# Attention sums read from the PSUM banks, and the recurrent decay squared by VectorE, in a four-layer hybrid decoder

**Profile.** How to read it: one execution, slowest core, us unless ns; L and a number is a source line. 1 busy time by engine, 2 the same in 40 slices (tenths; PEclk the granted TensorE clock), 3 DMA queues, 4 the chain that set the end, 5 groups by cost and what they waited for, 6 DMA issues and landing times.

```text
span 4086.6 us, 58496 instructions; the slowest of 8 cores (4065.0 to 4086.6 us)
## 1 busy us (share of the span) xinstructions
PE 3540.4 (87%) x19864; PEld 1814.4 (44%) x19864; DVE 1980.4 (48%) x3482; ACT 1772.2 (43%) x2889; POOL 216.3 (5%) x274
## 2 busy tenths in 40 slices
PE   6768879999877888999976888999987688899975
PEld 3335434554434444555433543455443344455533
DVE  4652464444663365444566246444366436544444
ACT  4766731112574772111367574111257587211121
POOL 1001000000001000000000100000000000000000
PEclk7889989999988899999988999999998899999986
DMA  8013133322413123223321312333231212323211
GB/s 201 11 17 48 54 78 37 42 37 52 89 16 40 34 65 63 37 37 42 82 43 16 52 54 65 47 40 39 37 104 21 37 36 69 59 37 42 37 31 58
DMA packets 228011, 204.92 MB, mean 50 GB/s; under 512 B 18108, under 2 KB 212156, under 8 KB 223628
## 3 DMA queue, kind: packets, MB, share of 16 engines
q0 software_dynamic: 200640, 97.07, 19.8%
q1 hardware_dynamic: 24204, 70.29, 5.5%
q10 hardware_dynamic: 2880, 33.82, 2.4%
HBM read 238.11 MB, written 43.20 MB: 69 GB/s over the span
## 4 chain that ended last, share of the span: by engine, by line
PE 71%; DVE 10%; ACT 8%; issue 6%; DMA 4%; SPq 0%; DVEq 0%; ACTq 0%
PE ps L911 22%; PE ps L875 21%; PE ps L808 5%; PE ps L687 5%; PE ps L857 4%; PE ps L833 4%; DMA HID<-ZT 3%; PE ps L784 3%; PE ps L740 3%; ACT ARENA L1136 2%; DVE ZT L1200 2%; PE ps L647 1%; DVE ARENA L1234 1%; DMA ARENA<-hin 1%; DVE MR L1396 1%
## 5 line engine op out<-in xcount | busy, mean ns | idle before, releaser
L911 PE MATMUL ps<-HID,WBA 128*128 128x512 bf16 (+2 forms) x5120 | 907.2, 340 | 10.7 <-DVE HID L1333 7.3
L875 PE MATMUL ps<-ZT,WBA 128*128 128x512 bf16 (+2 forms) x5120 | 905.5, 339 | 12.5 <-DVE ZT L1200 12.5
L1114 ACT ACTIVATE ARENA<-ps 128x512 f32<-128x512 f32 (+2 forms) x640 | 318.9, 515 | 1331.2 <-PE ps L875 1324.7
L911 PEld LDWEIGHTS ps<-HID,WBA 128*128 128x128 bf16 x5120 | 468.5, 98 | 446.7 <-issue 20.7
L875 PEld LDWEIGHTS ps<-ZT,WBA 128*128 128x128 bf16 x5120 | 466.6, 98 | 448.4 <-issue 24.7
L1136 ACT ACTIVATE ARENA<-ps 128x768 bf16<-128x768 f32 (+5 forms) x768 | 569.6, 780 | 159.0 <-PE ps L808 88.3
L1333 DVE TENSOR_TENSOR HID<-ARENA 128x512 bf16<-128x512 f32 (+2 forms) x640 | 367.4, 588 | 533.3 <-ACT ARENA L1114 533.3
L1382 DVE TENSOR_TENSOR HQ<-ps,HQ 128x512 f32<-128x512 f32 (+2 forms) x640 | 367.2, 586 | 508.7 <-PE ps L911 507.7
L808 PE MATMUL ps<-HQ 70*128 70x144 bf16 (+5 forms) x1792 | 404.2, 312 | 117.1 <-ACT ARENA L1136 107.0
L740 PE MATMUL ps<-ZT,WBA 128*128 128x512 bf16 (+2 forms) x1280 | 292.7, 387 | 131.4 <-ACT HQ L1021 129.5
L833 PE MATMUL ps<-ARENA,HID 128*128 128x144 bf16 (+5 forms) x1792 | 389.3, 312 | 10.3 <-DVE ZT L1343 10.3
(11 more groups left out here) (114 smaller groups left out, 2814.3 us busy)
## 6 DMA issues: line engine op xcount, KB each, us to landing
WBA<-w_up POOLq DMA_DIRECT2D x64, 512.0 KB, 6.1
WBA<-w_dn POOLq DMA_DIRECT2D x64, 512.0 KB, 5.4
hsp<-HQ SPq DMA_DIRECT2D x12, 2048.0 KB, 7.0
HQ<-hsp ACTq DMA_DIRECT2D x12, 2048.0 KB, 9.1
WBA<-w_in POOLq DMA_DIRECT2D x40, 512.0 KB, 7.9
HID<-ZT SPq DMA_DIRECT2D x96, 128.0 KB, 2.4
ARENA<-hin SPq DMA_DIRECT2D x16, 512.0 KB, 5.6
WBA<-w_out POOLq DMA_DIRECT2D x16, 512.0 KB, 11.0
```

The costliest lines, as they stand in the source:

```text
L875: x = mm_(PS[k % 4][:, 0:n], lhsT=w[:, kc, mm * 128:mm * 128 + 128], rhs=ZT[:, kc, t0:t0 + n], start=(kc == 0), stop=(kc == 7))
L911: x = mm_(PS[4 + k % 4][:, 0:n], lhsT=w[:, kc, mm * 128:mm * 128 + 128], rhs=HID[:, kc, t0:t0 + n], start=(kc == 0), stop=(kc == 7))
L1114: act_(out=RL[k % 4][:, 0:n], in_=PS[k % 4][:, 0:n], func=AF.Relu).then_inc(*KUA.up((l, g, u, mm, ti)))
```

**Timings so far.**

| | us |
|---|---|
| median of 3 runs | 4084.7 |
| lowest, highest | 4083.47, 4358.67 |
| the profiled execution: its time, its span | 4087.66, 4086.6 |
| TensorE busy in that span | 3540.4 (87%) |
| VectorE busy | 1980.4 (48%) |
| ScalarE busy | 1772.2 (43%) |
| chain that ended last, share of TensorE | 71% |
| the same, VectorE, ScalarE, transfers | 10%, 8%, 4% |
| in that chain, transfers into HID from ZT (the softmax sums) | 3% |

**Computes.**

```python
# per layer: h is (B, T=2064, 1024), float32
z = rmsnorm(h, attn_norm_g[l])
proj = z @ w_in[l]
q, k, v, f_logit, xr, yr = jnp.split(proj, splits, axis=-1)   # 512, 512, 512, 8, 512, 512
log_f = log_sigmoid(f_logit + b_f[l])
# forgetting attention, 8 heads of 64, causal
c = jnp.cumsum(log_f, axis=1)
s = q.k / sqrt(64) + c[t] - c[s];  p = softmax(s);  attn = p @ v
# recurrent block
xc = causal_depthwise_conv(xr, conv_w[l], conv_b[l])          # width 4
r = sigmoid(block_diag_linear(xc, w_ga, b_ga)); i = sigmoid(block_diag_linear(xc, w_gx, b_gx))
log_a = 8 * r * log_sigmoid(lru_L);  a = exp(log_a)
u = sqrt(-expm1(2 * log_a)) * i * xc                          # needs a * a
hr = associative_scan(h[t] = a[t] * h[t-1] + u[t])
rec = hr * gelu(yr)
mix = concat(rmsnorm(attn, attn_out_g[l]), rmsnorm(rec, rec_out_g[l]))
h = h + mix @ w_out[l]
z = rmsnorm(h, mlp_norm_g[l])
h = h + relu(z @ w_up[l]) ** 2 @ w_down[l]                    # 4096 wide
```

**Modification.** In the front, ScalarE no longer squares the decay `RA` into `RM`; VectorE does, as one product over all four channels. VectorE's order in a window was product, input product and convolution for each channel in turn. Now it has the products and input products of all four channels first, then the convolution of channels 0 and 1, the square, and the convolution of channels 2 and 3. The cumulative forget gate and its split into three bf16 parts, six operations of VectorE on 8 partitions, stood together in the last window (n == 4), and are now spread over windows 0 to 3.

In attention, VectorE copied both banks of a group whole into `RAW`, two transfers moved the sums to the partitions of the outputs, ScalarE took Ln and Exp(-x) in place, and VectorE multiplied in two halves. Now VectorE copies the two output halves into `OT`, ScalarE takes the Ln of the two sum halves straight out of the banks into the partitions wanted, then one Exp, and VectorE multiplies once, in place. A bank is given back when both have read it. The lag from a group's end to its Ln goes from 6 slots to 2, to its product from 8 to 4; `OT` grows from 5 to 7 buffers and `ASQ` moves to the space of `RAW`. The norm of a finished window comes 6 slots into the next one instead of 10, the output projections have new slots, two of window 1 move ahead of the tail, and window 0's begin after 2 MLP products of the tail instead of after 6.

```diff
@@ front_dve: order of VectorE
             if n < 5:
                 yield ("u1", n, c)
+        for c in range(4):
             if n + 1 < 5:
                 for s in CONV:
                     yield (s, n + 1, c)
+            if c == 1 and n < 5:
+                yield ("aa", n)
@@ att_order
-            slots.insert(first[J] + 10, ("n", J + 1, 0, ()))
+            slots.insert(first[J] + 6, ("n", J + 1, 0, ()))
-    for J, a, d, z in ((4, first[3] + 14, 5, first[3] + 55), (3, first[2] + 14, 4, first[2] + 46), (2, first[1] + 14, 2, first[1] + 31)):
+    for J, at, z in ((4, (12, 17, 22, 27, 32, 37, 42, 47), 55), (3, (11, 14, 18, 22, 26, 30, 34, 38), 46),
+                     (2, (11, 13, 15, 18, 20, 22, 24, 26), 31)):
         for m in range(8):
-            fill[a + d * m] = ("out", J, m)
-        fill[z] = ("n2", J)
+            fill[first[J - 1] + at[m]] = ("out", J, m)
+        fill[first[J - 1] + z] = ("n2", J)
+    fill[first[0] + 12] = ("out", 1, 0)
+    fill[first[0] + 14] = ("out", 1, 1)
-    tail = [("out", 1, m) for m in range(8)] + up[0:3] + [("n2", 1)] + up[3:6] + [("out", 0, m) for m in range(8)]
-    tail += up[6:10] + [("n2", 0)] + up[10:16]
+    tail = [("out", 1, m) for m in range(2, 8)] + up[0:2] + [("out", 0, 0), ("out", 0, 1), ("n2", 1)] + [("out", 0, m) for m in range(2, 8)]
+    tail += up[2:6] + [("n2", 0)] + up[6:16]
-        slots.append(("n", 0, 0, ()) if i == 7 else ("gap", 0, 0, ()))
+        slots.append(("n", 0, 0, ()) if i == 4 else ("gap", 0, 0, ()))
@@ buffers
-    OT = take([128, 5, 512], F32)
-    ASQ = take([128, 4, 512], BF16)
+    OT = take([128, 7, 512], F32)
-    RAW = [[ZT[:, 4 + 2 * i + ab, 0:1024].bitcast(F32) for ab in range(2)] for i in range(2)]
+    ASQ = ZT[:, 4:8, 0:512]
@@ sp: the transfers of the sums
-                nc.sync.dma_start(out=LN[g % 2][0:64, 0:n], in_=RAW[g % 2][0][64:128, 0:n]).then_inc(sem, 16)
-                nc.sync.dma_start(out=LN[g % 2][64:128, 0:n], in_=RAW[g % 2][1][0:64, 0:n]).then_inc(sem, 16)
@@ pe: values
                             e.wait_ge(*KEV[l, g - 2 + ab, 1 - ab])
+                            e.wait_ge(*KLA[l, g - 2 + ab, 1 - ab])
@@ act: front
-                e.wait_ge(*KRA[l, "a", n, 3])
-                if n > 0:
-                    e.wait_ge(*KRD[l, "rec", n - 1, 3])
-                act_(out=RM[:, :, 0:N], in_=RA[:, :, 0:N], func=AF.Square).then_inc(*KRA.up((l, "aa", n)))
                 evict(FILL[n + 1][1])
-                e.wait_ge(*KRA[l, "aa", n])
+                e.wait_ge(*KRD[l, "aa", n])
@@ act: attention
-                if t - 6 in GEND:
-                    e.wait_ge(*KLS[g % 2][l, g])
-                    act_(out=ln, in_=ln, func=AF.Ln).then_inc(*KLA.up((l, g, 0)))
-                    act_(out=ln, in_=ln, func=AF.Exp, scale=-1.0).then_inc(*KLA.up((l, g, 1)))
+                if t - 2 in GEND:
+                    ba, bb = ABANK[g]
+                    e.wait_ge(*KOA[l, g])
+                    act_(out=ln[0:64], in_=PS[ba][64:128, 0:n], func=AF.Ln).then_inc(*KLA.up((l, g, 0)))
+                    e.wait_ge(*KOP[l, t - 2])
+                    act_(out=ln[64:128], in_=PS[bb][0:64, 0:n], func=AF.Ln).then_inc(*KLA.up((l, g, 1)))
+                    act_(out=ln, in_=ln, func=AF.Exp, scale=-1.0).then_inc(*KLA.up((l, g, 2)))
@@ dve: front
+                for c in range(4):
                     if n + 1 < 5:
                         conv(n + 1, c)
+                    if c == 1 and n < 5:
+                        v.tensor_tensor(out=RM[:, :, 0:N], in0=RA[:, :, 0:N], in1=RA[:, :, 0:N], op=ALU.mult).then_inc(*KRD.up((l, "aa", n)))
-                if n == 4:
+                if n == 0:
                     v.tensor_tensor_scan(out=FC, data0=FL, data1=FL, initial=0.0, op0=ALU.add, op1=ALU.max).then_inc(*KFD.up((l, "c")))
+                if n == 1:
                     v.tensor_scalar(out=FP[0], in0=FC, scalar1=8.0, scalar2=None, op0=ALU.mult).then_inc(*KFD.up((l, "p0")))
                     v.scalar_tensor_tensor(out=FL, in0=FC, scalar=8.0, in1=FP[0], op0=ALU.mult, op1=ALU.subtract).then_inc(*KFD.up((l, "d0")))
+                if n == 2:
                     v.tensor_copy(out=FP[1], in_=FL).then_inc(*KFD.up((l, "p1")))
+                if n == 3:
                     v.tensor_tensor(out=FC, in0=FL, in1=FP[1], op=ALU.subtract).then_inc(*KFD.up((l, "d1")))
...
@@ dve: attention
-                    v.tensor_copy(out=RAW[g % 2][0][:, 0:n], in_=PS[ABANK[g][0]][:, 0:n]).then_inc(*KEV.up((l, g, 0)))
+                    v.tensor_copy(out=ot[0:64, 0:n], in_=PS[ba][0:64, 0:n]).then_inc(*KEV.up((l, g, 0)))
                     e.wait_ge(*KOP[l, t - 2])
-                    v.tensor_copy(out=RAW[g % 2][1][:, 0:n], in_=PS[ABANK[g][1]][:, 0:n]).then_inc(*KEV.up((l, g, 1)))
+                    v.tensor_copy(out=ot[64:128, 0:n], in_=PS[bb][64:128, 0:n]).then_inc(*KEV.up((l, g, 1)))
-                if t - 8 in GEND:
+                if t - 4 in GEND:
-                    v.tensor_tensor(out=ot[0:64, 0:n], in0=raw[0][0:64, 0:n], in1=ln[0:64, 0:n], op=ALU.mult)
-                    v.tensor_tensor(out=ot[64:128, 0:n], in0=raw[1][64:128, 0:n], in1=ln[64:128, 0:n], op=ALU.mult).then_inc(*KOD.up((l, g, 0)))
+                    v.tensor_tensor(out=ot[:, 0:n], in0=ot[:, 0:n], in1=ln[:, 0:n], op=ALU.mult).then_inc(*KOD.up((l, g, 0)))
```

More of the change, by code:

```diff
@@ L118, in front_act @@
                 yield ("a", n, c)
-            for s in ("aa", "ln", "mult"):
+            for s in ("ln", "mult"):
                 yield (s, n)
@@ L200 @@
 OFILLS = [OFILL[t] for t in sorted(OFILL) if OFILL[t][0] != "up"]
-OBANK = [7 if it[1] > 1 else (7, 5)[k % 2] for k, it in enumerate(OFILLS)]
+OBANK = [7 if it[1] > 1 or it in (("out", 1, 0), ("out", 1, 1)) else (5, 7)[k % 2] for k, it in enumerate(OFILLS)]
 OPREV = [max([i for i in range(k) if OBANK[i] == OBANK[k]], default=None) for k in range(len(OFILLS))]
@@ L404, in build @@
     KEV = C("s_att_ev", [(l, g, k) for l in layers for g in range(20) for k in range(2)])
-    KLS = [C("s_att_sum%d" % i, [(l, g) for l in layers for g in range(20) if g % 2 == i], 32) for i in range(2)]
-    KLA = C("s_att_ln", [(l, g, s) for l in layers for g in range(20) for s in range(2)])
+    KLA = C("s_att_ln", [(l, g, s) for l in layers for g in range(20) for s in range(3)])
     KOD = C("s_att_od", [(l, g, s) for l in layers for g in range(20) for s in range(2)])
@@ L612, in sp @@
             gate_rows(l)
-            for g in range(20):
-                shift(l, g)
             if l + 1 < nl:
@@ L843, in obank @@
                     e.wait_ge(*KEV[l, 18, 1])
+                    e.wait_ge(*KLA[l, 18, 1])
                 elif p is not None and OFILLS[p][0] == "out":
@@ L1149, in act @@
                     relu(*OFILL[t - 1][1:])
-                if t - 6 in GEND:
-                    g = GEND[t - 6]
+                if t - 2 in GEND:
+                    g = GEND[t - 2]
                     n = TT[GRP[g][0]][1]
                     ln = LN[g % 2][:, 0:n]
-                    e.wait_ge(*KLS[g % 2][l, g])
-                    act_(out=ln, in_=ln, func=AF.Ln).then_inc(*KLA.up((l, g, 0)))
-                    e.wait_ge(*KLA[l, g, 0])
-                    act_(out=ln, in_=ln, func=AF.Exp, scale=-1.0).then_inc(*KLA.up((l, g, 1)))
+                    ba, bb = ABANK[g]
+                    e.wait_ge(*KOA[l, g])
+                    if g >= 2:
+                        e.wait_ge(*KOD[l, g - 2, 0])
+                    act_(out=ln[0:64], in_=PS[ba][64:128, 0:n], func=AF.Ln).then_inc(*KLA.up((l, g, 0)))
+                    e.wait_ge(*KOP[l, t - 2])
+                    act_(out=ln[64:128], in_=PS[bb][0:64, 0:n], func=AF.Ln).then_inc(*KLA.up((l, g, 1)))
+                    e.wait_ge(*KLA[l, g, 1])
+                    act_(out=ln, in_=ln, func=AF.Exp, scale=-1.0).then_inc(*KLA.up((l, g, 2)))
                 if t - 1 in OFILL and OFILL[t - 1][0] == "n2":
@@ L1266, in dve @@
                                                op0=ALU.add, op1=ALU.mult).then_inc(*KRD.up((l, "u1", n, c)))
+                for c in range(4):
                     if n + 1 < 5:
                         conv(n + 1, c)
+                    if c == 1 and n < 5:
+                        N = TT[n][1]
+                        e.wait_ge(*KRA[l, "a", n, 3])
+                        if n > 0:
+                            e.wait_ge(*KRD[l, "rec", n - 1, 3])
+                        v.tensor_tensor(out=RM[:, :, 0:N], in0=RA[:, :, 0:N], in1=RA[:, :, 0:N], op=ALU.mult).then_inc(*KRD.up((l, "aa", n)))
                 if n + 1 < 5:
@@ L1324, in attmul @@
                 for c in cs:
-                    x = v.scalar_tensor_tensor(out=ZT[:, c, t0:t0 + n], in0=OT[:, GRP.index((J, c)) % 5, 0:n], scalar=PP[:, 60 + c:61 + c],
+                    x = v.scalar_tensor_tensor(out=ZT[:, c, t0:t0 + n], in0=OT[:, GRP.index((J, c)) % 7, 0:n], scalar=PP[:, 60 + c:61 + c],
                                                in1=ARS[:, 0:n], op0=ALU.mult, op1=ALU.mult)
@@ L1339, in dve @@
```

(23 more changed lines are left out.)

**Effect.** Run time went down by 2.3%.

The kernel after takes 3986.9 and 3989.9 us, the kernel before 4080.9 to 4084.7 us: the ratio is 0.9768 (95% interval 0.974 to 0.9797), 95 us less, where 120 us less was forecast. In the other two runs of the kernel after (4137.6 and 4479.3 us), in one run of the kernel before (4358.7 us) and in some of the experiments' runs, one die or both ran at a lower granted clock throughout: such runs are left out of the ratios and such dies out of the core means and stage figures, which leaves the experiment with the later reload without stages.

A forecast was written before the change was run, and what follows sets the result against it. It took ScalarE's chain to set the front's pace and TensorE to bound part of attention. Credits of 40 + 20 + 70 - 20 + 10 = 120 us less gave 3965 us, range 3895 to 4030 us.

The forecast's parts named there:

- Transfers: Attention: the sums no longer travel through two transfers, for which ScalarE waits 83.8 us; credited 70 us.
- the second logarithm: Attention: ScalarE runs two logarithms per group instead of one, at most 50 us more over 80 groups; charged 20 us.
- Forget gates: Front: six VectorE operations ahead of the recurrent output, spread over earlier windows, cut ScalarE's 58.2 us wait; credited 40 us.
- The square's move: Front: VectorE squares the decay, sparing ScalarE the square and most of its 36.0 us wait; credited 20 us.
- The order of the slots: Attention and its tail: earlier output projections and a shorter tail; credited 10 us.
- The way to the other side: Attention: banks freed only after ScalarE's read stop TensorE 1.6 us in each of 80 groups; some 130 us back, 4095 us.

The follow-up runs named there:

- the experiment with the later reload: The kernel before with the 2 MB load of window 0's residual issued after the last group's transfers have landed; 4064 to 4067 us, ratio 0.9944.

**Why the prediction was right, and which of its terms were mis-sized.**

The forecast was 3965 us (3895 to 4030), faster by over 2% with a chance of 0.80; measured were 3987 and 3990 us, a ratio of 0.9768. Direction and range held, the gain was 95 us where 120 us was forecast, and the shortfall lies in the front: attention was credited 60 us in all and brought 60, the front was credited 60 us and brought 34 to 40. That attention's sum came out was partly luck, as its terms were read from the wrong places.

**The main cause.** The larger part, 60 us, is that the softmax sums of attention no longer travel through transfers, and most of it is the wait for the last two of a layer's 20 groups. With only the front changed, the kernel took 0.9915 of the time before; with the sums read from the banks as well, the shorter lags that this allows, and the slots left as they were, 0.9765. With the inverse sums of the last two groups alone sent through two transfers each again, the new kernel took 4037 us, 49 us more, and 44 us of that lay between the last score and the first down projection. There TensorE has only output projections left, whose additions stand on VectorE behind the product that waits for the sums. Each layer's last wait for them was 8.9 to 11.0 us, and a good part of that comes from a 2 MB load of the residual that was issued at the same moment: with that load issued after them, the old kernel became 19 us faster and its longest wait for the sums fell from 11.0 to 4.9 us. The Trainium skill's page "DMA: Bandwidth & Descriptors", in its section "Issuing engines are not separate DMA queues", says that DMAs started by different engines run on the same 16 DMA engines and interleave. The trace agrees: the sums' transfer and the load were issued by two engines, and the transfer took 9.8 us where the median of such transfers is 2.4 us. The rest of the 95 us, 34 to 40 us, is the front, mostly the six forget-gate operations that no longer stand together in the last window.

**Transfers, credited 70 us, and the second logarithm, charged 20 us.** Together 50 us against 60 us measured, but both terms were read from the wrong place. Of the 83.8 us that ScalarE waited for transfers, the four waits at the layers' ends make up about 39 us, and the tail in which they stand became 53 us shorter, 44 us of it by the last two groups' transfers alone. In the second layer of the kernel before, TensorE stopped for 4.65 us and again for 3.83 us, and behind each stop it worked about 5 us at the lower clock level (0.52 and 0.51 of the full clock). The other 45 us of waits were mostly hidden; the stretch of the scores gained 2.8 us per layer from the new sum path, and TensorE's idle time in it did not change (31.5 us). That is already net of the second logarithm, whose 9.6 us per layer more of ScalarE's busy time (165.0 to 174.6 us) are not seen in the stretch.

**Forget gates, credited 40 us.** They stood on VectorE ahead of the output for which ScalarE's last gelu waits, and spreading them was to take most of that wait away. Nearly right: with the six operations together again in the last window the kernel took 4023 us, 35 us more, and ScalarE's wait ahead of the last gelu went back from 32.0 to 58.8 us.

**The square's move, credited 20 us: the step that failed.** The prediction took a wait of 36.0 us and squares of some 32 us off ScalarE and let most of it return. Even more returned: of these 68 us, 52.9 us are now a wait for VectorE's square behind two channels of convolution. In window 0, where ScalarE never had to wait, it now waits 5.4 us. With the square and VectorE's old order back, the front was only 2.3 us longer per layer, 9 us in all, where 20 us was credited. That run's whole time was 4014 us, 25 us more, which looks like the credit, but 14 us of it came in the scores, where the same instructions ran at a mean granted clock of 0.936 instead of 0.961; layers of one kernel differ as much there. On the old attention the whole new front, square and forget gates together, brought only 34 us by the mean span of a core, not the 60 us credited or the 35 + 25 us of undoing each alone. What sets the clock in the scores stays open.

**The order of the slots, credited 10 us.** No gain from it was measured: with the old slots the kernel took 0.9765 of the time before, with the new ones 0.9768, and a core's mean span was 3980.9 and 3982.1 us. With the new slots the tail is 1.0 us shorter and the scores are 2.3 us longer per layer.

**The way to the other side.** The prediction feared stops of 1.6 us at each of 80 groups while a bank waits for ScalarE. They exist, 29.7 us in 55 waits, and none is over 1.0 us: ScalarE's logarithm and VectorE's copy read the two halves of a bank side by side, in the second layer's last group from 1485.68 and 1485.70 us on.

**What to carry to other kernels.**

Look for a small transfer on the critical path that is issued beside a big one: its median over the span (2.4 us) says nothing about the one place where it takes 10 us, and one such place per layer can hold much of a gain: 44 of the 95 us here. Price a wait where no filler work is left by what stops behind it, clock included, and a wait in mid-stream by nothing until a run shows it. Moving an operation to an idle engine helps little when it lands in that engine's queue behind work that its consumer doesn't need.

**What the runs showed of the hardware.**

- ScalarE's Ln over 64 partitions and 512 columns, read from a bank and written to the other 64 partitions, took 0.59 us; over 128 partitions, from SBUF to SBUF, it took 0.62 us. Half the partitions saved next to nothing.
- A stall of TensorE can cost more than itself. Behind one of 4.65 us and one of 3.83 us it worked about 5 us each at a granted clock of 0.52 and 0.51, and 4 matmuls took 1.86 us instead of 1.02 us. Behind one of 0.67 us it stayed at 1.00.
- In the MLP, where TensorE hardly stops, a layer's stretch took 401.5 to 403.6 us on all cores at a granted clock of 0.996 to 1.00, whatever was changed elsewhere. Nearly all the scatter between cores and layers lies in front and attention, whose stage means were granted 0.86 to 0.97 in front and scores; one and the same stretch of scores took 211 to 227 us in the kernel before. A comparison of stages there needs the mean over cores and layers, not one core.
